# One instruction per modulation row, gate2 inside the first FFN tile, a new load order, and six fc2 blocks written back one tile later

## The diff under test

The four rows of a vector are taken out of PSUM by one instruction over all 128 partitions (two for a gate), with the unused partitions cleared at the start; a gate is spread by four products with a one-row selector in place of two with a tile of ones. The products, the row and the gate of gate2 (vector 5) stand after fc1 of block 0 of FFN 0, no longer before the FFN loop. SyncE loads the modulation blocks 4 to 7 before the small tensors, and holds x of tile 2 and the blocks from 8 on until w_u is in; w_out's load is held until block 11 is in. The order of several stages of tiles 0 to 3 on ScalarE and VectorE in the load phase, and their places in FFN 0, move by one to three steps. The fc2 blocks 6 to 11 aren't written back in FFN 0; FFN 1 loads them from fp32 a second time and writes them back then. At the end of each FFN tile, the residual of the first half is done before the second half's norm factor, and the store of the tile before is issued two slabs later in the last four FFNs.

```diff
+LATE = range(6, 12)
...
-        mrow4 = rl[:].rearrange("p a (b n) -> p (a b) n", b=2)
+        selb = rl[:, 1, :].rearrange("p (j m) -> p j m", j=4)
...
-        def slab_loads(sl, G):
-
-            first = len([g for g in range(16) if g % 3 == sl and g <= G])
-            later = len([g for g in range(16, G + 1) if g % 3 == sl])
-            return first, later
+        def cast(G):
+
+            return G < 16 or G - 16 in LATE
+
+        def written(G):
+
+            return G < 16 and G not in LATE or G - 16 in LATE
+
+        def casts(G):
+            return len([g for g in range(G % 3, G + 1, 3) if cast(g)])
+
+        def reads(G):
+            return len([g for g in range(G % 3, G + 1, 3) if not cast(g)])
+
+        def writes(sl, G):
+
+            return len([g for g in range(sl, G, 3) if written(g)])
+
+        def copy_of(q):
+
+            return 16 + q if q in LATE else q
...
         def sp_slab(e, G):
             i, q = divmod(G, 16)
             sl = G % 3
-            first, later = slab_loads(sl, G)
-            if i == 0:
-                e.wait_ge(S["f2p%d" % sl], 16 * first)
+            if written(G):
+                e.wait_ge(S["f2p%d" % sl], 16 * casts(G))
                 e.dma_start(out=slab_rows(fc2s_d, q), in_=fc2buf[:, sl, :, :]).then_inc(S["f2w%d" % sl], 16)
-            else:
+            elif not cast(G):
+                c = copy_of(q)
                 e.wait_ge(S["p_fc2"], G - 2)
-                e.wait_ge(S["f2w%d" % (q % 3)], 16 * (q // 3 + 1))
-                e.wait_ge(S["f2w%d" % sl], 16 * first)
+                e.wait_ge(S["f2w%d" % (c % 3)], 16 * writes(c % 3, c + 1))
+                w(e, "f2w%d" % sl, 16 * writes(sl, G))
                 e.dma_start(out=fc2buf[:, sl, :, :], in_=slab_rows(fc2s_d, q)).then_inc(S["f2r%d" % sl], 16)
...
             sp_x_load(e, 0)
+            for n in range(4, 8):
+                sp_ada(e, n)
+            sp_x_load(e, 1)
             e.dma_start(out=vg[:, 0, :], in_=wspT_d[:, :]).then_inc(S["l_ws"], 16)
             e.dma_start(out=Bt[:].rearrange("p h t -> p (h t)"), in_=bspb_d[:, :]).then_inc(S["l_bt"], 16)
-            for n in range(4, 7):
-                sp_ada(e, n)
-            sp_x_load(e, 1)
-            sp_ada(e, 7)
+            e.wait_ge(S["g_init"], 5)
             for j in range(4):
                 e.dma_start(out=rows_sb[32 * j:32 * j + 1, :, :].rearrange("p r n -> p (r n)"),
                             in_=rows_d[j:j + 1, :]).then_inc(S["l_rw"], 16)
+            e.wait_ge(S["l_winu"], 16)
             sp_x_load(e, 2)
             for n in range(8, 16):
...
         def pool_slab(e, G):
-            if G >= 16:
+            if not cast(G):
                 return
+            i, q = divmod(G, 16)
             sl = G % 3
             if G >= 3:
                 e.wait_ge(S["p_fc2"], G - 2)
-                e.wait_ge(S["f2w%d" % sl], 16 * (G // 3))
-            e.dma_start(out=fc2buf[:, sl, :, :], in_=slab_rows(fc2_d, G)).then_inc(S["f2p%d" % sl], 16)
+                w(e, "f2w%d" % sl, 16 * writes(sl, G))
+            e.dma_start(out=fc2buf[:, sl, :, :], in_=slab_rows(fc2_d, q)).then_inc(S["f2p%d" % sl], 16)
...
             e.wait_ge(S["l_wa7"], 16)
             e.dma_start(out=w_u[:], in_=winu_d.rearrange("p (k n) -> p k n", k=8)).then_inc(S["l_winu"], 16)
             e.dma_start(out=w_v[:], in_=winv_d.rearrange("p (k n) -> p k n", k=8)).then_inc(S["l_winv"], 16)
-            e.dma_start(out=w_out_sb[:], in_=wout_d.rearrange("p (k n) -> p k n", k=8)).then_inc(S["l_wout"], 16)
...
+            for st_, t in (("P1", 0), ("P2", 0), ("P3", 0), ("F", 0)):
+                pool_stage(e, st_, t)
+            e.wait_ge(S["l_wa3"], 32)
+            e.dma_start(out=w_out_sb[:], in_=wout_d.rearrange("p (k n) -> p k n", k=8)).then_inc(S["l_wout"], 16)
...
-            e.wait_ge(S["d_row"], 24)
+            e.wait_ge(S["d_row"], 6)
             pool_slab(e, 0)
             e.wait_ge(S["p_o"], 8)
...
-                    if i == 0 and jp >= 2:
-                        pool_slab(e, jp + 1)
+                    if n >= 2:
+                        pool_slab(e, n + 1)
...
         def pe_gate(e, v):
-            e.wait_ge(S["d_row"], 4 * v + 4)
+            e.wait_ge(S["d_row"], v + 1)
             e.wait_ge(S["d_mc"], 2 if v == 2 else 4)
             e.wait_ge(S["d_bt"], 1)
-            for hf in range(2):
-                ins = e.matmul(ps[:, hf, :], lhsT=ones, rhs=rl[:].rearrange("p a n -> p (a n)")[:, hf * 512:(hf + 1) * 512],
+            for j in range(4):
+                ins = e.matmul(ps[:, j // 2, (j % 2) * 256:(j % 2) * 256 + 256], lhsT=selb[:, j, :], rhs=mrow,
                                start=True, stop=True)
             ins.then_inc(S["p_bc"], 1)
...
-            pe_ada_vector(e, 5)
             pe_stage(e, "G0", 2)
+            pe_stage(e, "J", 0)
             pe_stage(e, "G1", 2)
-            pe_stage(e, "J", 0)
-            pe_gate(e, 5)
             for i in range(NT):
                 h2T = hP[:, i % 2]
...
+                    if n == 0:
+                        pe_ada_vector(e, 5)
...
                         pe_stage(e, st_, t)
+                    if n == 0:
+                        pe_gate(e, 5)
...
                         act_stage(e, st_, t)
+                    if n == 0:
+                        act_gate(e, 5)
...
+        def dve_resf(e, i, s, stg):
+            e.wait_ge(S["d_rf"], 2 * i + s + 1)
+            e.wait_ge(S["d_gf"], 2 * i + s + 1)
+            e.scalar_tensor_tensor(out=xs(i % NX, s), in0=stg, scalar=sm[:, k_f + 3 * s + 1:k_f + 3 * s + 2],
+                                   in1=xs(i % NX, s), op0=ALU.mult, op1=ALU.add).then_inc(S["d_resf"], 1)
+
+        def dve_row(e, step, v):
+
+            e.wait_ge(S["p_ada"], 4 * v + 4)
+            src = ps[:, FB[v % 2], 0:256]
+            w(e, "p_col", len([u for u in range(v) if VEC[u] not in (2, 5)]))
+            w(e, "p_bc", 1 if v > 2 else 0)
             if VEC[v] in (2, 5):
                 r = 0 if VEC[v] == 2 else 2
-                w(e, "p_bc", 1 if v == 5 else 0)
-                e.wait_ge(S["g_init"], 3)
                 e.wait_ge(S["l_rw"], 64)
-                step.up(e.tensor_tensor(out=mrow4[at, j, :], in0=src, in1=rows_sb[at, r, :], op=ALU.add))
+                step.up(e.tensor_tensor(out=mrow, in0=src, in1=rows_sb[:, r, :], op=ALU.add))
                 step.wait(e)
-                e.tensor_tensor(out=mrow4[at, j, :], in0=mrow4[at, j, :], in1=rows_sb[at, r + 1, :],
-                                op=ALU.mult).then_inc(S["d_row"], 1)
+                e.tensor_tensor(out=mrow, in0=mrow, in1=rows_sb[:, r + 1, :], op=ALU.mult).then_inc(S["d_row"], 1)
                 return
-            e.wait_ge(S["g_init"], 4)
-            w(e, "p_col", len([u for u in range(v) if VEC[u] not in (2, 5)]))
-            e.tensor_copy(out=mrow[at, :], in_=src).then_inc(S["d_row"], 1)
+            e.tensor_copy(out=mrow, in_=src).then_inc(S["d_row"], 1)
...
                         dve_stage(e, step, st_, t)
+                    if 16 * i + jp == 0:
+                        dve_row(e, step, 5)
...
+                    if s == 1:
+                        dve_resf(e, i, 0, flat2(tmp))
                     dve_rstd_one(e, step, sm[:, c_ssf + s:c_ssf + s + 1], k_f + 3 * s, "d_rf")
-                for s in range(2):
-                    stg = flat2(tmp) if s == 0 else flat2(vg)
-                    e.wait_ge(S["d_rf"], 2 * i + s + 1)
-                    e.wait_ge(S["d_gf"], 2 * i + s + 1)
-                    e.scalar_tensor_tensor(out=xs(i % NX, s), in0=stg, scalar=sm[:, k_f + 3 * s + 1:k_f + 3 * s + 2],
-                                           in1=xs(i % NX, s), op0=ALU.mult, op1=ALU.add).then_inc(S["d_resf"], 1)
+                dve_resf(e, i, 1, flat2(vg))
```

More of the change, by code:

```diff
@@ L63 @@
     "a_sqm", "a_relu", "a_sqf",
-    "d_sc", "d_wp", "d_fold", "d_row", "d_mc", "d_bt", "d_bb", "d_step", "d_r1", "d_r2", "d_h1", "d_h2", "d_t1", "d_t2",
+    "d_psz", "d_sc", "d_wp", "d_fold", "d_row", "d_mc", "d_bt", "d_bb", "d_step", "d_r1", "d_r2", "d_h1", "d_h2", "d_t1", "d_t2",
     "d_zc", "d_s2", "d_pf", "d_rv", "d_vn", "d_ev", "d_gm", "d_rm", "d_res", "d_gf", "d_rf", "d_resf",
@@ L227, in stages @@
                 for jp, st_ in ((0, "B"), (1, "C"), (1, "P0"), (2, "D"), (2, "P1"), (3, "E"), (3, "P2"), (4, "P3"),
-                                (5, "F"), (5, "P4"), (7, "G0"), (8, "G1")):
+                                (5, "F"), (5, "P4"), (6, "G0"), (6, "G1")):
                     at[jp].append((st_, 3))
@@ L233, in stages @@
             if i + 4 < NT:
-                b = 9 if i == 0 else 7
-                for jp, st_ in ((4, "A1"), (5, "A2"), (b, "B"), (b + 1, "C"), (b + 1, "P0"), (b + 2, "D"), (b + 2, "P1"),
+                b = 7
+                for jp, st_ in ((2 if i == 0 else 4, "A1"), (3 if i == 0 else 5, "A2"), (b, "B"), (b + 1, "C"), (b + 1, "P0"), (b + 2, "D"), (b + 2, "P1"),
                                 (b + 3, "E"), (b + 3, "P2")):
@@ L240, in stages @@
```

(105 more changed lines are left out.)

## The program it belongs to

```python
D_MODEL, BATCH, SEQ, D_A, CHUNK, D_FF = 1024, 8, 4096, 512, 128, 4096
mod = jax.nn.silu(c) @ w_ada + b_ada                       # six vectors of 1024
shift1, scale1, gate1, shift2, scale2, gate2 = split(mod, 6)
h = rms_norm(x, norm1_pre) * (1.0 + scale1) + shift1
z = h @ w_in                                               # 1024 x 1536
y_a = spatial_gating(z[..., :2 * D_A], ...)                # gelu, layer norm, causal 128x128 mix, u * mixed
y_b = multiscale_pool(z[..., 2 * D_A:], ...)               # trailing means of 2, 4, 8, 16 minus the token
mix = concatenate([y_a, y_b]) @ w_out
x = x + gate1 * rms_norm(mix, norm1_post)
h = rms_norm(x, norm2_pre) * (1.0 + scale2) + shift2
f = jnp.square(jax.nn.relu(h @ w_fc1)) @ w_fc2             # 1024 -> 4096 -> 1024
x = x + gate2 * rms_norm(f, norm2_post)
```

## Baseline

| | |
|---|---|
| time, median of 3 runs | 1379.21 us (1378.51 to 1379.62) |
| the profiled execution: time, span of its slowest core | 1384.72 us, 1383.2 us |
| spans of cores 0 to 3 and 4 to 7 (median), granted TensorE clock | 1379.7 us at 0.962; 1370.1 us at 0.978 |
| busy share of the span: TensorE, VectorE, ScalarE, GpSimd | 94%, 42%, 34%, 29% |
| chain that ended last: TensorE, VectorE, DMA, issue | 73%, 8%, 8%, 5% |

### Its profile

One profiled execution on the slowest core, in us unless ns is written; L12 is line 12 of the kernel. 1 busy time (PEld: TensorE's weight loads), 2 busy tenths in 40 slices (PEclk: granted clock), 3 DMA queues, 4 the chain that ended last, 5 costly groups with the idle time before them and its releaser, 6 DMA issues.

```text
span 1383.2 us, 26662 instructions; the slowest of 8 cores (1366.8 to 1383.2 us)
## 1 busy us (share of the span) xinstructions
PE 1297.6 (94%) x9018; PEld 846.3 (61%) x9018; DVE 586.7 (42%) x1405; ACT 472.0 (34%) x873; POOL 397.8 (29%) x411
## 2 busy tenths in 40 slices
PE   4869798989999999999999999999999999999996
PEld 2444364546666676767666666766676766666663
DVE  1357725163363535263544536353536444212122
ACT  1242332223343433424343434334243432232221
POOL 0112123132333224142423232231424233323231
PEclk9989787779999999999999999999999999999998
DMA  9998979853343525344343435252534434455453
GB/s 259 280 255 244 167 154 190 177 164 126 125 167 106 183 93 183 102 154 141 124 168 124 168 95 183 98 183 101 166 124 138 153 123 153 144 169 176 152 180 111
DMA packets 54573, 217.85 MB, mean 158 GB/s; under 512 B 6180, under 2 KB 6308, under 8 KB 49832
## 3 DMA queue, kind: packets, MB, share of 16 engines
q1 hardware_dynamic: 50264, 194.09, 42.5%
q0 software_dynamic: 4176, 22.05, 10.3%
HBM read 213.01 MB, written 25.17 MB: 172 GB/s over the span
## 4 chain that ended last, share of the span: by engine, by line
PE 73%; DVE 8%; DMA 8%; issue 5%; SPq 2%; ACT 2%; DVEq 1%; POOL 0%; ACTq 0%; POOLq 0%
PE ps L539 27%; PE ps L655 26%; PE ps L520 7%; PE ps L469 4%; PE ps L479 4%; PE ps L450 3%; DMA fc2buf<-w_fc 3%; DMA fc_sb<-wada 2%; DMA w_v<-w_inv 2%; DMA fc2buf<-fc2s 1%; DVE hP L872 1%; PE ps L432 1%; DMA fc2s<-fc2buf 1%; SPq L261 1%; ACT junk L731 1%
## 5 line engine op out<-in xcount | busy, mean ns | idle before, releaser
L539 PE MATMUL ps<-fc2buf,hid 128*128 128x512 bf16 x2048 | 488.7, 385 | 20.0 <-DMA fc2buf<-w_fc 16.4
L655 PE MATMUL ps<-hP,fc_sb 128*128 128x256 bf16 x4096 | 494.0, 275 | 0.0
L398 POOL TENSOR_TENSOR hid<-rl 128x512 bf16<-128x512 f32 x256 | 283.2, 1108 | 648.5 <-ACT rl L815 625.1
L655 PEld LDWEIGHTS ps<-hP,fc_sb 128*128 128x128 bf16 x4096 | 402.9, 99 | 87.0 <-issue 3.9
L539 PEld LDWEIGHTS ps<-fc2buf,hid 128*128 128x128 bf16 x2048 | 201.2, 99 | 222.5 <-issue 40.5
L815 ACT ACTIVATE rl<-ps 128x512 f32<-128x512 f32 x256 | 152.4, 595 | 346.8 <-PE ps L655 346.6
L520 PE MATMUL ps<-w_out_sb,yT 128*128 128x512 bf16 x448 | 104.1, 387 | 0.4 <-DVE xb L959 0.4
L1121 DVE TENSOR_TENSOR tmp<-ps,gp 128x1024 f32<-128x1024 f32 x16 | 19.6, 1225 | 187.3 <-ACT junk L825 187.3
L343 POOL TENSOR_TENSOR tmp<-tmp 128x265 f32<-128x265 f32 (+1 forms) x78 | 50.4, 647 | 147.8 <-DVE tmp L884 142.2
L683 ACT ACTIVATE hP<-ps,mc 128x256 bf16<-128x256 bf16 x128 | 61.7, 562 | 62.2 <-PE ps L432 55.5
L939 DVE TENSOR_SCALAR sm<-sm 128x2 f32<-128x2 f32 x16 | 4.7, 291 | 182.3 <-ACT vg L726 182.3
(11 more groups left out here) (102 smaller groups left out, 974.3 us busy)
## 6 DMA issues: line engine op xcount, KB each, us to landing
fc2buf<-fc2s SPq DMA_DIRECT2D x240, 512.0 KB, 3.5
fc_sb<-wada SPq DMA_DIRECT2D x24, 1024.0 KB, 24.2
xb<-x SPq DMA_DIRECT2D x32, 512.0 KB, 5.9
out<-xb SPq DMA_DIRECT2D x32, 512.0 KB, 2.9
fc_sb<-w_fc POOLq DMA_DIRECT2D x8, 1024.0 KB, 21.2
fc2buf<-w_fc POOLq DMA_DIRECT2D x16, 512.0 KB, 9.5
fc2s<-fc2buf SPq DMA_DIRECT2D x16, 512.0 KB, 6.2
w_out_sb<-w_out POOLq DMA_DIRECT2D x1, 2048.0 KB, 39.2
```

Source lines behind the costliest of these rows:

```text
L398: e.tensor_tensor(out=hid[:, n % 3, :], in0=rl[:, jp % 2, :], in1=rl[:, jp % 2, :], op=ALU.mult).then_inc(S["g_hid"], 1)
L539: ins = e.matmul(ps[:, 2 * s + hf, :], lhsT=hid[:, n % 3, jj * T + s * 128:jj * T + (s + 1) * 128], rhs=fc2buf[:, sl, jj, hf * 512:(hf + 1 ...
L655: ins = e.matmul(ps[:, FB[jp % 2], jj * T:(jj + 1) * T], lhsT=fc1_sb[:, jp // 4, k, (j % 8) * 128:(j % 8 + 1) * 128], rhs=h2T[:, k, :], st ...
```

## Expected

The prediction took TensorE to set the end, with gains only in the load phase and FFN 0. Its terms, 8 + 5 - 4 - 1 = 8 us gained, gave 1371 us, range 1358 to 1384.

## On the chip

The kernel needs nearly the same time, 0.24% more.

The changed kernel took 1382.12 us (median of 14 runs), the kernel before 1379.29 us (14 runs). The ratio is 1.0024, with a 95% interval of 1.0016 to 1.0032: slower by about 3 us, where 8 us less had been forecast.

What follows compares the result with a forecast made beforehand.

Steps and rivals of the forecast that it cites:

- the change can gain only in the load phase and FFN 0 and lose only there or in FFN 1: Whole kernel: past the first FFN tile TensorE is never idle for long, so later tiles had no term in the sum.
- I take 8 of these 11.7 us as gained before FFN 0: Load phase: TensorE's waits, 4.1 us for w_v and 7.6 us for row copies, shrink; gain 8 us.
- to the other side of the first fc1 block: no gain in the sum: Start of FFN 0: gate2's 64 fp32 matmuls, 3.63 us, only move; no gain, but the first fc2 slab is delayed.
- the last one, 4.74 us before block 15: FFN 0: of 16.4 us of fp32 slab waits, this one and a small one ahead can go; gain 5 us.
- the two that were to stay: FFN 0: slab waits for blocks 5 and 8, lying before the loads that stop waiting for writes; no gain counted.
- gave back 4 us: FFN 0: it starts earlier while DMA engines are full, with fc1's later weights and first slabs still due; loss 4 us.
- FFN 1 now reads six slabs of twice the bytes: FFN 1: six larger slab reads and six writes, with room at a DMA share of 0.43; loss 1 us.
- strongest way to the other side: Late first slab (6 us), FFN 1's cast slabs (six blocks at 2 us), front's 8 us swallowed: 1386 us; slower by over 0.2%: 0.16.

## Looking back

### Why the prediction was wrong

The forecast was 1371 us, 8 us less than before; the kernel took 1382.1 us against 1379.3 us and came out 3 us slower. The main cause is one stage, the spatial mix of a later tile, that now runs one block later in eleven of the sixteen FFN tiles and costs 10.7 us. In the order of their weight:

1. **A step was missing: stage F of FFN 1 to 11.** The forecast said that the change can gain only in the load phase and FFN 0 and lose only there or in FFN 1, and took everything behind as unchanged, on the ground that TensorE is hardly idle there. But the change also moves the spatial mix of a later tile from block 12 to block 13 in eleven FFNs. This is the main cause of the outcome: done alone on the kernel before it cost 10.7 us (1386.5 against 1375.9 us), and undone in the changed kernel it brought the time to 1371.2 us. Each of the FFNs 2 to 11 became 0.98 us longer, and TensorE waited for GpSimd's squared hid (the input of fc2), twice a tile and 1.0 us in all (9.1 us in 18 waits from 400 to 1100 us), since the mix's 2.1 us multiplication on GpSimd now sits, after an idle 1.8 us, right ahead of the last two squarings of the tile. A full TensorE was taken to mean that nothing can be lost there; here each new wait was lost in full, once per tile.

2. **"I take 8 of these 11.7 us as gained before FFN 0": the size failed, as the waits moved and did not vanish.** The 11.7 us were TensorE's waits for w_v and for VectorE's row copies. The first fc1 block did start 13.5 us earlier on core 5 (158.0 against 171.5 us). But the second started at 174.5 against 174.2 us. Between the two now lie the gate2 products (3.6 us), its spreading (3.75 us) and waits of 3.0 us for VectorE's hbf and 2.7 us for the gate2 row. The waits for w_v (2.5 us) and w_u (3.7 us) did go on core 5, but waits for ScalarE and VectorE of up to 4.5 us stand in the load phase in their place. The one-instruction rows made VectorE less busy (557.7 against 585.3 us on core 5), yet TensorE's wait for row copies went from 7.5 to 8.9 us: the longest, 7.5 us, is for a single copy that itself took 0.42 us, so TensorE waits for the copy's place in VectorE's order and not for its length. All parts of the change other than the spatial mix's place and the later store together brought no gain: 1371.2 us with all of them and the store, 1370.1 us with the store alone, on one chip.

3. **The products of gate2 "only" move "to the other side of the first fc1 block: no gain in the sum": a cost was left out.** With gate2 ahead of the loop again and the spatial mix in block 12, two runs on another chip took 1367.8 us against 1371.2 us, and FFN 0 ended about 3 us earlier on average over the cores. By these numbers the rest of the change gained some 2 us (1367.8 against 1370.1 us with the store alone), which gate2's place took back; the load order, the rows and the moved stages were not run one by one.

4. **Of the waits for fp32 slabs in FFN 0, "the last one, 4.74 us before block 15 ..., and the small one ahead of it are what can go: 5 us": the wrong waits, and the wrong reason.** The forecast itself says that only the loads of blocks 9 to 14 stop waiting for a write. The load of block 15 follows block 12, whose write-back stays: in the changed kernel it waited 5.56 us for that write on core 6, and TensorE then 3.44 us for the slab. In the kernel before, that load had waited for no write; GpSimd issued it late, behind a wait of 9.9 us for VectorE's pooling. TensorE's waits for fp32 slabs did fall, from 20.4 to 7.6 us on core 5, but by the two that were to stay: those for blocks 5 and 8 (9.6 and 4.6 us) are gone, while those from block 12 on came to 7.6 us, against 6.3 us before. What stands in their place is a wait of 6.2 us for GpSimd's yT and one of 2.8 us for VectorE, ahead of the w_out products of tile 3, which the change puts into block 6 where they stood in blocks 7 and 8. With the spatial mix put back and all slabs written back in FFN 0, TensorE's waits for slabs there were 8.0 us, against 8.7 us with blocks 6 to 11 written back in FFN 1, and the time 1372.6 against 1371.2 us, with the difference in FFN 2 to 11: the later write-back gained nothing in FFN 0. The mark after FFN 0 was on average 1 us later in the changed kernel on cores 4 to 7 (3.4 us on core 5), not earlier. The forecast read the DMA share of 1.02 as full engines and gave back 4 us for it. The 4 us were a reserve that no run measures. The Trainium skill, "Perfetto Trace Analysis", "Identifying the Most-Contended Engine", calls occupancy misleading for the 16 DMA engines and goes by HBM utilization instead. The trace agrees that the share alone does not show a limit: it was about as high with 181 GB/s (200 to 230 us, core 5 before) as with 272 GB/s (30 to 100 us).

5. **"FFN 1 now reads six slabs of twice the bytes ... I charge 1 us": there was room, and the charge was not needed.** With the spatial mix put back, FFN 1 took 75.9 to 78.0 us over the cores with the second load and 75.9 to 77.9 us without it: nothing to be seen.

6. **Not priced at all: the store of the last four FFNs, two slabs later.** Alone it gained 5.7 us (1370.1 against 1375.9 us), since SyncE no longer waited for the residual ahead of the next slab read. Had it not been there, the change would have lost some 8.5 us (2.8 + 5.7, an estimate from these runs).

So the sum on one chip is +10.7 us for the spatial mix, -5.7 us for the store and +1.1 us for all the rest: +6.1 us, where +2.8 us was measured. The changed kernel was not run on that chip. Its 1382.1 us lie 6.2 us above the 1375.9 us of the kernel before there; the other 3.4 us are that the kernel before took 1379.3 us where the result was measured. Why it was slower there isn't shown; in its one execution with a clock on record, cores 0 to 3 had 0.962. The forecast's strongest way to the other side was the late first slab and the second loads, 1386 us. The second loads cost nothing that can be seen, and the gate's place, to which the late first slab belongs, about 3 us; the 10.7 us came from neither.

### What to carry to other kernels

In a stretch where one engine is full, look at every edit that acts once per iteration, however small, before the large ones that act once: 1 us in each of 11 tiles outweighed everything done to the load phase. The critical place here is the end of an iteration, where the last products have no others ahead of them; what stands on a helper engine just ahead of its last result should be early, not late. On a queue that both stores and prefetches, put the store behind the reads that its data would otherwise hold up. And take an earlier start of a stage as a gain only when the stage's end is shown to be earlier too, on more than one core.

### What was unexpected in the hardware's numbers

From 170 to 310 us of the profile of before, in four windows, cores 0 to 3 show a granted clock of 0.71 to 0.81 where cores 4 to 7 show 0.83 to 0.98; from 310 to 350 us all have 0.97 to 1.00. In the same execution the 16 products of fc1 of block 0 took 2.26 us on core 0 and 1.91 us on core 5, though both start within a microsecond of each other. In the trace of after no core's mean clock is below 0.975. The forecast took its rows from core 0. From 200 to 230 us TensorE was busy there for 23.3 us with 121 products, and for 20.1 us with 110 products on core 5, so the busy time that it read was in part this clock and not the program's.
